# A three-tap convolution taken from TensorE to ScalarE, VectorE and GpSimd in an encoder block

### What is the reference?

```python
def depthwise_conv(x, w, b):          # centred, zero padding, one filter per channel
    ...
...
    un = rms_norm(h, norm_ffn_g[l])
    up = depthwise_conv(un @ w_up[l], ffn_dw_w[l], ffn_dw_b[l])   # width 3, 5632 channels
    a, val = jnp.split(up, 2, axis=-1)
    h = h + (jax.nn.silu(a) * val) @ w_down[l]
return rms_norm(h, norm_final_g)
```

### Which lines change?

The two halves are accumulated in f32 rows `acc` in SBUF, one for each half. ACT writes the middle tap with the bias from PSUM (`mid`); VectorE adds the taps of the next and the previous token from the same PSUM bank into the row, shifted by one (`next`, `prev`); ACT applies Silu from the row, and GpSimd multiplies the two halves. The windows of Silu and of the product lie one token behind the tile. The tap matmuls, the diagonal matrices and the bf16 rows are gone; each half has four PSUM banks. GpSimd still issues the loads of weights, between its products. The sync queue's function is unchanged.

```diff
-            dga = [sb(st, "dga%d" % i, [128, 3, 128], BF16) for i in range(2)]
...
-            ua = [sb(st, "ua%d" % i, [128, S_LEN + 2], BF16) for i in range(2)]
...
-            sa = [sb(st, "sa%d" % i, [128, 512], F32) for i in range(2)]
+            acc = [sb(st, "acc%d" % i, [128, S_LEN + 2], F32) for i in range(2)]
+            sa = [sb(st, "sa%d" % i, [128, 513], F32) for i in range(2)]
...
+            def window(n):
+                i, t = n // 8, n % 8
+                if t == 0:
+                    return i - 1, 3585, 4096
+                return i, (0 if t == 1 else 512 * t - 511), 512 * t + 1
+
+            def gate(e, n):
+                i, x0, x1 = window(n)
+                if x0 == 0 and i >= 2:
+                    e.wait_ge(up_out[i % 2], 16 * (i // 2))
+                e.wait_ge(up_sa, n)
+                e.wait_ge(up_prev[1], n)
+                tt(e, ab[i % 2][:, x0:x1], sa[n % 2][:, 0:x1 - x0], acc[1][:, x0 + 1:x1 + 1], ALU.mult).then_inc(up_ab, 1)
...
             def up_pool(e):
+                load(e, 0)
+                load(e, 1)
                 for i in range(22):
...
+                    for n in range(8 * i + 1, 8 * i + 9):
+                        gate(e, n)
+                    if i < 20:
+                        load(e, i + 2)
...
             def up_pe(e):
-                for i in range(22):
+                for n in range(176):
+                    i, t = n // 8, n % 8
                     b = i % 2
...
-                            mm(e, bank(4 + m % 2), [(dga[b][:, k, :], ua[b][:, t * 512 + k: t * 512 + k + 512])
-                                                    for k in range(2)]).then_inc(up_ca, 1)
...
+                    for v, w in ((0, wua[b]), (1, wuv[b])):
+                        if n >= 4:
+                            e.wait_ge(up_prev[v], n - 3)
+                        mm(e, bank(4 * v + n % 4), [(w[:, kc, :], uT[:, kc, tok(t)]) for kc in range(8)]).then_inc(up_mm[v], 1)
 
             def up_act(e):
...
+                for n in range(178):
+                    i, t = n // 8, n % 8
+                    if n < 176:
+                        for v in range(2):
+                            e.wait_ge(up_mm[v], n + 1)
+
+                            if i >= 1 and v == 1:
+                                e.wait_ge(up_ab, n - 7)
+                            e.activation(out=acc[v][:, 1 + t * 512: 513 + t * 512], in_=bank(4 * v + n % 4), func=AF.Identity,
+                                         bias=vcol(V_FB + 22 * v + i), scale=vcol(V_FW + (22 * v + i) * 3 + 1)
+                                         ).then_inc(up_mid[v], 1)
+                    if n >= 2:
+                        m = n - 1
+                        _, x0, x1 = window(m)
+                        e.wait_ge(up_prev[0], m)
+                        if m >= 3:
+                            e.wait_ge(up_ab, m - 2)
+                        e.activation(out=sa[m % 2][:, 0:x1 - x0], in_=acc[0][:, x0 + 1:x1 + 1], func=AF.Silu).then_inc(up_sa, 1)
 
             def up_dve(e):
...
+                for n in range(177):
+                    if n < 176:
+                        i, t = n // 8, n % 8
+                        for v in range(2):
+                            row = acc[v][:, t * 512: t * 512 + 512]
+                            e.wait_ge(up_mid[v], n + 1)
+                            stt(e, row, bank(4 * v + n % 4), vcol(V_FW + (22 * v + i) * 3 + 2), row,
+                                ALU.mult, ALU.add).then_inc(up_next[v], 1)
+                    if n >= 1:
+                        i, t = (n - 1) // 8, (n - 1) % 8
+                        for v in range(2):
+                            row = acc[v][:, 2 + t * 512: 2 + t * 512 + 512]
+                            e.wait_ge(up_next[v], min(n + 1, 176))
+                            stt(e, row, bank(4 * v + (n - 1) % 4), vcol(V_FW + (22 * v + i) * 3), row,
+                                ALU.mult, ALU.add).then_inc(up_prev[v], 1)
```

More of the change, by code:

```diff
@@ L1182, in build @@
             wuv = [sb(st, "wuv%d" % i, [128, 8, 128], BF16) for i in range(2)]
-            dga = [sb(st, "dga%d" % i, [128, 3, 128], BF16) for i in range(2)]
-            dgv = [sb(st, "dgv%d" % i, [128, 3, 128], BF16) for i in range(2)]
-            ua = [sb(st, "ua%d" % i, [128, S_LEN + 2], BF16) for i in range(2)]
-            uv = [sb(st, "uv%d" % i, [128, S_LEN + 2], BF16) for i in range(2)]
-            sa = [sb(st, "sa%d" % i, [128, 512], F32) for i in range(2)]
+            acc = [sb(st, "acc%d" % i, [128, S_LEN + 2], F32) for i in range(2)]
+            sa = [sb(st, "sa%d" % i, [128, 513], F32) for i in range(2)]
             ab = [sb(st, "ab%d" % i, [128, S_LEN], BF16) for i in range(2)]
@@ L1191, in build @@
             up_pad = sem("up_pad")
[L1192 to L1200, removed]
+            up_mm = [sem("up_amm"), sem("up_vmm")]
+            up_mid = [sem("up_mida"), sem("up_midv")]
+            up_next = [sem("up_nexta"), sem("up_nextv")]
+            up_prev = [sem("up_preva"), sem("up_prevv")]
             up_sa = sem("up_sa")
@@ L1203, in build, with load @@
             up_out = sems("up_out", 2)
+            def window(n):
[10 more added lines that the diff above has]
+                tt(e, ab[i % 2][:, x0:x1], sa[n % 2][:, 0:x1 - x0], acc[1][:, x0 + 1:x1 + 1], ALU.mult).then_inc(up_ab, 1)
+            def load(e, i):
+                b = i % 2
+                if i >= 2:
+                    e.wait_ge(up_mm[0], 8 * (i - 1))
+                    e.wait_ge(up_mm[1], 8 * (i - 1))
+                e.dma_start(out=wua[b][:], in_=w_ua_d[i]).then_inc(up_wa[b], 16)
+                e.dma_start(out=wuv[b][:], in_=w_uv_d[i]).then_inc(up_wv[b], 16)
             def up_pool(e):
+                load(e, 0)
+                load(e, 1)
                 for i in range(22):
[L1207 to L1213, removed]
+                    if i == 1:
                         for q in range(11):
                             e.dma_start(out=wd[:, 2 * q:2 * q + 2], in_=w_d_d[:, 2 * q:2 * q + 2]).then_inc(wd_in, 16)
+                    for n in range(8 * i + 1, 8 * i + 9):
+                        gate(e, n)
+                    if i < 20:
+                        load(e, i + 2)
             def up_sp(e):
@@ L1266, in up_act @@
-            def up_act(e):
[L1267 to L1286, removed]
@@ L1288, in up_dve @@
-            def up_dve(e):
[L1289 to L1324, removed]
@@ new lines, in up_pe @@
+                    if t == 0:
+                        e.wait_ge(up_wa[b], 16 * (i // 2 + 1))
+                        e.wait_ge(up_wv[b], 16 * (i // 2 + 1))
+                    for v, w in ((0, wua[b]), (1, wuv[b])):
+                        if n >= 4:
+                            e.wait_ge(up_prev[v], n - 3)
+                        mm(e, bank(4 * v + n % 4), [(w[:, kc, :], uT[:, kc, tok(t)]) for kc in range(8)]).then_inc(up_mm[v], 1)
+            def up_act(e):
+                e.wait_ge(up_pad, 2)
+                for n in range(178):
[15 more added lines that the diff above has]
+                        e.activation(out=sa[m % 2][:, 0:x1 - x0], in_=acc[0][:, x0 + 1:x1 + 1], func=AF.Silu).then_inc(up_sa, 1)
@@ new lines, in up_dve @@
+            def up_dve(e):
+                for v in range(2):
+                    e.memset(acc[v][:], 0.0).then_inc(up_pad, 1)
+                e.wait_ge(up_pad, 2)
+                for n in range(177):
[8 more added lines that the diff above has]
+                        i, t = (n - 1) // 8, (n - 1) % 8
+                        for v in range(2):
+                            row = acc[v][:, 2 + t * 512: 2 + t * 512 + 512]
+                            e.wait_ge(up_next[v], min(n + 1, 176))
+                            stt(e, row, bank(4 * v + (n - 1) % 4), vcol(V_FW + (22 * v + i) * 3), row,
+                                ALU.mult, ALU.add).then_inc(up_prev[v], 1)
```

### Where does the old version spend its time?

One profiled execution on the slowest core, in us unless ns is written; L12 is line 12 of the kernel. 1 busy time (PEld: TensorE's weight loads), 2 busy tenths in 40 slices (PEclk: granted clock), 3 DMA queues, 4 the chain that ended last, 5 costly groups with the idle time before them and its releaser, 6 DMA issues. The chain is left out here.

```text
span 3439.4 us, 45170 instructions; the slowest of 8 cores (3418.6 to 3439.4 us)
## 1 busy us (share of the span) xinstructions
PE 3086.9 (90%) x14824; PEld 1388.7 (40%) x14824; DVE 1755.7 (51%) x2562; ACT 1003.1 (29%) x1682; POOL 397.7 (12%) x301
## 2 busy tenths in 40 slices
PE   3999999979999798989898479979999999998999
PEld 2444444434444344343433234434444444443444
DVE  5666666642222144756555524456666666663222
ACT  5111111123333233636454522212222222221111
POOL 4000000053524200000000023320000000000000
PEclk9999999989999888677687589999999999999999
DMA  6312000021211221121121065435111111124553
GB/s 204 58 36 56 19 19 19 13 82 48 87 55 64 49 34 24 37 32 38 20 31 25 20 168 168 155 116 104 37 50 44 39 55 38 45 73 149 190 178 132
DMA packets 203008, 241.39 MB, mean 70 GB/s; under 512 B 108448, under 2 KB 159776, under 8 KB 197408
## 3 DMA queue, kind: packets, MB, share of 16 engines
q1 hardware_dynamic: 187088, 198.13, 18.8%
q0 software_dynamic: 15696, 40.38, 7.1%
HBM read 188.47 MB, written 90.37 MB: 81 GB/s over the span
## 5 line engine op out<-in xcount | busy, mean ns | idle before, releaser
L43 DVE SCALAR_TENSOR_TENSOR ps<-t_z,t_vecs,ps 128x512 f32<-128x512 bf16 x448 | 336.6, 754 | 97.4 <-PE ps L34 57.3
L34 PE MATMUL ps<-t_uT,t_wua 128*128 128x512 bf16 x1408 | 335.6, 382 | 12.0 <-DMA t_wuv<-w_uv 7.3
L34 PE MATMUL ps<-t_z,t_dg 128*128 128x512 bf16 x1536 | 340.0, 379 | 0.0
L34 PE MATMUL ps<-t_uT,t_wuv 128*128 128x512 bf16 x1408 | 333.3, 380 | 0.0
L34 PE MATMUL ps<-t_wd,t_actt 128*128 128x512 bf16 x1408 | 305.8, 380 | 13.7 <-DMA t_actt<-act_scr 13.7
L819 ACT ACTIVATE t_pT<-ps 128x512 bf16<-128x512 f32 (+1 forms) x404 | 225.9, 573 | 155.3 <-PE ps L716 153.8
L1285 ACT ACTIVATE t_sa<-ps,t_vecs 128x512 f32<-128x512 f32 x176 | 120.9, 687 | 426.4 <-DVE ps L43 426.4
L1307 DVE CAST t_uv<-ps 128x512 bf16<-128x512 f32 x176 | 122.2, 695 | 221.7 <-PE ps L34 221.7
L34 PEld LDWEIGHTS ps<-t_z,t_dg 128*128 128x128 bf16 x1536 | 149.1, 97 | 183.0 <-issue 1.9
L34 PEld LDWEIGHTS ps<-t_wd,t_actt 128*128 128x128 bf16 x1408 | 138.1, 98 | 181.4 <-issue 16.5
L34 PEld LDWEIGHTS ps<-t_uT,t_wua 128*128 128x128 bf16 x1408 | 138.1, 98 | 180.2 <-issue 20.1
(11 more groups left out here) (129 smaller groups left out, 4107.4 us busy)
## 6 DMA issues: line engine op xcount, KB each, us to landing
t_xt<-x SPq DMA_DIRECT2D x64, 512.0 KB, 4.7
act_scr<-t_ab SPq DMA_DIRECT2D x22, 1024.0 KB, 3.9
t_actt<-act_scr SPq DMA_DIRECT2D x14, 1408.0 KB, 11.3
h_scr<-t_hT SPq DMA_DIRECT2D x32, 512.0 KB, 5.0
t_ht<-h_scr SPq DMA_DIRECT2D x32, 512.0 KB, 3.9
out<-t_ot SPq DMA_DIRECT2D x32, 512.0 KB, 3.2
v_scr<-t_vt SPq DMA_DIRECT2D x32, 390.0 KB, 2.5
y_scr<-t_yb SPq DMA_DIRECT2D x8, 1024.0 KB, 4.1
```

The costliest lines, as they stand in the source:

```text
L34: ins = e.matmul(out, lhsT=l, rhs=r, start=(i == 0), stop=(i == last))
L43: return e.scalar_tensor_tensor(out=out, in0=in0, scalar=scalar, in1=in1, op0=op0, op1=op1)
```

### How fast was the old version?

| what | value |
|---|---|
| time, median of 3 | 3441.87 us |
| profiled execution, its own time | 3441.1 us |
| its span, slowest core | 3439.4 us |
| spans of the 8 cores | 3418.6 to 3439.4 us |
| PE busy | 3086.9 us (90%) |
| DVE busy | 1755.7 us (51%) |
| ACT busy | 1003.1 us (29%) |
| POOL busy | 397.7 us (12%) |

### What happened to the run time?

Faster: a run takes 5.3% less time than it did.

The changed kernel takes 3260.19 us (median); the ratio to the kernel before is 0.9467, 95% interval 0.9444 to 0.9490, which is 5.3% faster. (Ratios, and the times given for the experiments, are of undisturbed executions; in the others one die runs at a lower clock.)

What follows compares the result with a forecast made beforehand. TensorE was taken to bound the up-projection stage: 153 us for removed tap matmuls plus 25 us of row-end waits, together 178 us off the kernel before, gave 3264 us, range 3245 to 3335 us.

Steps and rivals of the forecast that it cites:

- The pace: Up-projection stage: TensorE sets the pace, 4.32 us per tile for twenty matmuls in line, 3.46 for the remaining sixteen.
- The two terms of the sum: Up-projection stage: 153 us for removed tap matmuls and 25 us for row ends, together 178 us gained.
- Tap matmuls: Up-projection stage: removing four tap matmuls per tile saves TensorE 0.87 us each tile, 153 us over 176 tiles.
- Row ends: Up-projection stage: TensorE waits 31 us at 22 row ends; one loop over all tiles saves 25 of them.
- That the moved work fits: Up-projection, per 3.46 us tile: VectorE 3.0 us, ScalarE 2.1 us, GpSimd 1154 ns; all fit, handoffs stay hidden.
- The way to slower: Up-projection: GpSimd and VectorE exclude each other, product doubles to 2.3 us, tile 5.3, kernel 3584 us; slower 0.05.

### Why was the prediction right?

**Main cause.** TensorE's own matmul time set the pace of the up-projection stage, before and after, and the change took four of twenty matmuls per tile from it. The stage fell from 791.3 to 610.7 us, and the kernel from 3441.87 to 3260.19 us. With four matmuls per tile that do nothing useful put back, and everything else as changed, the kernel took 3410 us: 150 us of the gain are TensorE's time alone. The rest is waits of TensorE that went with the old loop: 29 us at the ends of the rows and 6 us at the start of the stage, less 4 us for one new wait for weights.

**The pace, and why the taps counted in full.** The prediction read 4.32 us per tile from the starts of matmuls, with twenty in line, and forecast 3.45 for sixteen. The trace after shows 3.45. Nothing else replaced TensorE as the limit, which is the point at which such a forecast can fail: with twelve matmuls per tile in place of sixteen the kernel went on to 3132 us, and only there VectorE became busy for the whole of a 280 us stretch, at 2.63 us per tile where TensorE alone needs 2.59.

**The two terms of the sum.** The prediction gave 153 us for the tap matmuls and 25 us for the row ends, 178 in all; the stage gained 180.6. That the sum is this close is partly luck: both terms were a little off, in opposite directions, and two more that it did not have, one of each sign, nearly cancel.
- *Tap matmuls.* Between the first and the last start of the stage lie 692 of the 704, since the taps of the last three tiles come behind them: 692 x 0.216 = 149.5 us, against 153.
- *Row ends.* The prediction put all 31 us beyond 176 equal tiles at the row ends and counted 25 of them. At each row end TensorE lost 1.37 us, 28.8 us at the 21 between these two starts, and all of it went.
- *Start of the stage* (not in the prediction). Before, TensorE waited at its third tile for ACT's first copy, which waited for four memsets of 3.47 us, and ran slower right after, 6.8 us in all. The changed kernel has two memsets of 3.47 us and does not wait there; its first matmuls cost 1.1 us over their pace. That is 5.7 us.
- *A new wait* (not in the prediction). At the fourth row TensorE starts 5.41 us after the start of the last group of matmuls, not 1.73, because the weights come late: 3.7 us lost. GpSimd issues that load behind its products of a row and behind the 11 loads of the down-projection's weights, and a row lasts 28 us where it lasted 36. With the products moved to VectorE, and these loads as they are, the load went out 7 us earlier and the wait was gone.

Together 149.5 + 28.8 + 5.7 - 3.7 = 180.3 us. Two runs bear the division out. With four matmuls put back the stage is 757.0 us, 146.3 us longer than in the changed kernel (about 150 without the new wait, which it does not have). One loop over all tiles, with the taps still on TensorE, shortened the stage from 791.3 to 756.4 us, by the row ends and by the wait at the start, which that edit moved ahead of the first matmul; its whole time fell by only 21 us, as the stage began 14.5 us later.

**That the moved work fits.** VectorE was put at 3.0 us per tile by 751 ns a pass; a pass lasts 744 ns, but the next begins 0.66 us after it, so that four need 2.64 us when they follow each other, and in the changed kernel VectorE is busy for 79%, not 87%. ScalarE was put at three passes of 687 ns; they are two of 780 and one of 618, 2.18 us in all where 2.1 was forecast. GpSimd's product takes 1097 ns where 1154 was forecast. VectorE's slack was underrated, and this had no effect on the time.

**The way to slower.** The prediction feared that GpSimd and VectorE shut each other out at SBUF. They did not: VectorE's tap passes last 744 ns beside GpSimd's products and 743 ns with the products moved to VectorE, and that kernel took 3262.65 us, the same within the scatter. GpSimd's products last 1097 ns (median, 1221 at most), far from the 2.3 us feared. The Trainium skill, on the page "SBUF — State Buffer" under "Who interferes with whom", says that a VectorE instruction with at most one SBUF input, outside the two-port modes, does not contend with GpSimd. The tap pass has one tensor in PSUM and one in SBUF, and these two numbers agree.

### What carries over to other kernels?

Where the starts of matmuls follow each other without a gap, work taken from TensorE is worth its full time, provided that each engine that takes it over stays below the new, shorter period; that is what to add up, by engine and per tile. The pace of a helper is its distance from start to start, not its duration. Look also at the ends of loops: a drain of 1.4 us at each row end made 29 of the 181 us of this gain, and one loop over all tiles took it away without moving any work. And work put on the engine that issues loads delays those loads: here one of them came 4 us too late.

### What did the runs show of the hardware?

Consecutive VectorE tap passes over 512 f32 columns last 730 to 750 ns but start 0.66 us apart (nine in 6.00 us with twelve matmuls per tile), so a sum of durations overstates what VectorE needs by about a tenth.

An ACT pass over 512 columns from PSUM took 601 ns as a plain copy (before), 687 ns with a bias column (before), and 780 ns with a bias and a scale column (after): 86 and 93 ns for each column operand, although function and output type differ as well. The Trainium skill, on the page "ScalarE: Activation LUTs" under "What ACT_TABLE_LOAD costs", puts each such operand at about 93 ns; these rows give 93 for one and 86 for the other.

The product of two f32 tiles of 128x512 took 1097 ns on GpSimd and 685 ns on VectorE. A memset of 4098 columns took 3473 ns on VectorE both in bf16 (before) and in f32 (after).
